# One step of a hybrid decoder layer: the page-score matmuls cut into halves, the scan blocks issued one projection earlier, and one wait of the attention transposes moved

## The chip, the core and the metric

The kernel runs on one core of one Trainium2 chip. The metric is the device time in microseconds of one launch, the median of several runs. A core has TensorE (PE, with its weight loads shown apart as PEld), VectorE (DVE), ScalarE (ACT), GpSimd (POOL) and SyncE (SP, which only starts transfers). Every engine works through its own list of instructions in order, and waits on semaphores for the others.

## What is computed

One inference step of a single decoder layer for two groups that share all weights: a prompt of 512 tokens, and 8 sampled sequences of one token each, with 2048 cached tokens in pages of 128. Everything is float32. Cut to what matters here:

```python
h = rmsnorm(x, norm_mix_pre)
q, kv, gn, u, gm = split(h @ w_in)              # 16 query heads, 3 x (K, V) of 4 heads, gates, 512 scan channels
o_cmp = attention over compressed blocks of 32 tokens
o_slc = attention over the 16 selected blocks of 64 tokens
o_win = attention over the last 512 tokens
y_s5, h_last = s5(u, h0)                        # complex linear recurrence, 32 groups x 64 states
m = sigmoid(g_a) * (o_nsa @ w_branch_nsa) + sigmoid(g_b) * (glu(gelu(y_s5)) @ w_branch_s5)
x = x + rmsnorm(m @ w_out)
x = x + rmsnorm(square(relu(rmsnorm(x) @ w_mlp_up)) @ w_mlp_down)
```

For the 8 sampled tokens the selected branch needs the scores of every query head against all 2048 cached keys of its sequence: `einsum('bqghd,bqgksd->bqghks', q, k_g)`. The change touches how these scores are made, and where pieces of the scan stand.

## The kernel before

The kernel is written engine by engine, with each engine's order laid down by hand; TensorE's order in the first 270 us comes from a list, `UNITS` (built by `projection_units`). The tokens stand side by side: 512 of the prompt and 8 of the samples, 520 columns in all, worked as two halves of 260.

**The units.** A unit of kind `gemm` multiplies one 128-column tile of `w_in` with all tokens: 8 chunks of K by 2 halves, 16 matmuls (L2174, in the helper `gemm`), into one of two pairs of PSUM banks; ACT copies the pair out (L1084), and `open_pair` makes TensorE wait until the pair that it used two units ago has been copied. Units `("tr", c, m)` transpose a finished K/V tile back into rows (L2152, five transposes), units `("y", ii)` make the scan's output for a quarter of the channels (L2253 to L2255), `("h0",)` transposes the samples' old states (two transposes, L2152) and `("st",)` the new states.

**The scan.** Behind a unit named in `ENDS_BEHIND`, TensorE makes the chunk ends of quarter ii (`chunk_ends`, 8 matmuls, L2286). For ii = 0 it waits there for `tables_done`, which DVE gives after its last table instruction (L1517); for ii > 0 it waits for `ends_free`, given when DVE has read the chunk ends of the quarter before (L1596). DVE then runs its scan block for the quarter (L1578 to L1609, about 11.5 us), at whose end `h_ready` allows the unit `("y", ii)`. DVE's first block also stands behind its page-row arithmetic (L1546 to L1551). ACT copies the channels into place for quarter ii behind the units in `COPIES_BEHIND` (L1049 to L1052).

**The page scores.** The pages' keys arrive in 16 pieces of 128 tokens by 8 page slots (`key_loads` on SP, L770, and indirect transfers on POOL, L935) in seven buffers `KL`. DVE transposes piece k in blocks of 32 by 32 into one half of `KT` (L1618, `keys(k)`), and TensorE multiplies two pieces at once with the masked queries `QM` of sequence b (`key_scores(b)`, L2302): 32 matmuls of 32 rows, 32 output rows and 512 columns, which sit on the 16 small tiles of the array, two to a tile, and accumulate in banks 4 to 7 over all 8 calls. DVE may overwrite a half of `KT` when the call before has ended (`k_done`). The 8 calls stand behind units named in `KEYS_BEHIND`: behind the second K/V projection, and then in seven of the eleven places behind a `tr` unit that another projection or `gn` follows, or behind the last `tr`. Such a stretch of one projection and one `tr`, with or without a call, is called a slot below.

SP also loads, between page keys, the weights and the position rows of the compression (`compression_weights`, L755 to L759, 1 KB pieces of 4-byte elements among them), once the fourth piece of keys has been transposed (`kt_ready` 4). Later pieces of keys wait for a buffer (`wait_key_buffer`).

**The prompt's attention** (430 to 610 us) is a list of 48 tasks. In step n TensorE makes the scores of task n (L2467), transposes the probabilities of task n - 2 (`probs`, L2152) and multiplies those of task n - 3 with the values (L2498, L2503). The transposes of head j = 0 go into bank 5, which ACT copies out (L1265, `at_a`); those of j = 1 into bank 6, which DVE copies out (L1862, `at_d`). POOL scales the probabilities of j = 0 (L709, `as_p`), DVE those of j = 1 (`as_pw`).

After that come the merge, the output projection and the MLP as Strassen-like products (L2620), which the change doesn't touch.

Of the kernel before, what the change touches and what calls it, by code (L numbers as in the profile page):

```python
# [18 lines left out]
NB = 8  # L19
# [130 lines left out]
def projection_units():  # L150
# [6 lines left out]
    q_units = {i: ("gemm", ("q", (i // 4,)), i % 4, P, ("q", i)) for i in range(8)}  # L157
    rest = [q_units[6], ("h0",), q_units[7], q_units[4], q_units[5], ("y", 0), q_units[0], ("y", 1), q_units[1],
            ("y", 2), q_units[2], ("y", 3), q_units[3], ("st",)]
    prev = None  # L160
# [16 lines left out]
def label(unit):  # L177
# [9 lines left out]
U_Y = [AT["y", ii] for ii in range(4)]  # L187
ENDS_BEHIND = [("q", 7), ("q", 4), ("y", 0), ("y", 1)]
COPIES_BEHIND = {("u", 3): 0, ("q", 6): 1, ("q", 7): 2, ("q", 4): 3}
NKU = 2 * NB  # L190
KEYS_BEHIND = {("kv", 0, 1): 0, ("tr", 0, 1): 1, ("tr", 0, 2): 2, ("tr", 1, 0): 3, ("tr", 1, 2): 4, ("tr", 2, 0): 5,
               ("tr", 2, 1): 6, ("tr", 2, 3): 7}
KV_TILES = [(c, m) for c in range(3) for m in range(4)]


def build(nc, a):
    with ExitStack() as ctx:
# [234 lines left out]
        KL += [R[:, c:c + 2048] for c in (4096, 6144, 8192)]  # L432
        KT = R[:, 10240:14336]
        QM = R[:, 14336:16384]
# [563 lines left out]
        def _(act):  # L998
# [166 lines left out]

            act.wait_ge(k_done, NB)
            act.wait_ge(s5_store, 32)
# [242 lines left out]
        def _(dve):  # L1410
# [201 lines left out]
            def keys(k):  # L1612

                dve.wait_ge(keys_sp[key_buffer(k)], key_count(k))
                dve.wait_ge(keys_pool[key_buffer(k)], key_count(k))
                if k >= 2:
                    dve.wait_ge(k_done, k // 2)
                V.transpose(KT[:, 2048 * (k % 2):2048 * (k % 2) + 2048], KL[key_buffer(k)]).then_inc(kt_ready, 1)  # L1618

# [81 lines left out]

            dve.wait_ge(k_done, NB)
            permute(0)
# [444 lines left out]
        def _(pe):  # L2148
# [140 lines left out]

            def key_scores(b):  # L2290

                if b == 0:
                    pe.wait_ge(qm_ready, 1)
                    pe.wait_ge(ends_free, 4)
                pe.wait_ge(kt_ready, 2 * b + 2)
                keys = KT.rearrange("p (x c) -> p x c", c=256)
                for dh in range(2):
                    for a4 in range(4):
                        rows = slice(32 * a4, 32 * a4 + 32)
                        for g in range(NG):  # L2300
                            c0 = 64 * g + 32 * dh
                            ins = M(PS[32 * g:32 * g + 32, 4 + a4, :], QM[rows, 256 * b + c0:256 * b + c0 + 32],  # L2302
                                    keys[rows, :, c0:c0 + 32], start=(b == 0 and dh == 0),
                                    stop=(b == NB - 1 and dh == 1))
                ins.then_inc(k_done, 1)

            for u, unit in enumerate(UNITS):
                projection(u, unit)
                if u - 1 in last_of.values():
                    pe.wait_ge(pair_full, u)  # L2310
                    pe.sem_inc(slab_used, 1)
                if label(unit) in ENDS_BEHIND:
                    chunk_ends(ENDS_BEHIND.index(label(unit)))
                if label(unit) in KEYS_BEHIND:
                    key_scores(KEYS_BEHIND[label(unit)])
            pe.wait_ge(pair_free, UA)
# [154 lines left out]
            def probs(n):  # L2471

                t, p, h, r, nx = TASKS[n]
                for j in range(2):
                    if n >= 1:
                        pe.wait_ge(at_d if j else at_a, n)
                    pe.wait_ge(as_pw if j else as_p, n + 1)
# [344 lines left out]
```

## Time and profile before

| what | value |
| --- | --- |
| runs (3) | 1264.34, 1274.24, 1276.32 us |
| median | 1274.24 us |
| the profiled execution's own time | 1274.24 us |
| its span (first to last instruction) | 1272.4 us |
| mean granted TensorE clock | 0.985 of full |
| TensorE busy | 1217.0 us |

The time of an execution is its span and 1.84 us around it. The profile is that of the execution that gave the median. In a row, a start is counted from the beginning of the span; "busy" sums an engine's instructions; a bracket tells how long the engine had stood idle before, and what released it. Each float32 matmul stands in the trace as two records (two passes), so 16 matmuls are "x32".

### The profile page before, as it was taken

How to read it: one execution, taken by the hardware profiler on the slowest of the kernel's cores; microseconds unless marked ns; L12 is line 12 of the kernel's file. 1: busy time of each engine (PE TensorE's matmuls, PEld its weight loads, DVE VectorE, ACT ScalarE, POOL GpSimd, SP SyncE). 2: the span in 40 equal slices, each digit the busy share in tenths (PEclk: the TensorE clock that was granted, in tenths of full speed). 3: DMA queues.
4: the chain of work that ended last, by engine and by line, in shares of the span. 5: the costliest groups of instructions: out<-in, count | busy, mean ns of one | idle time of the engine just before them, and what ended most of it. 6: DMA issues, size and time to landing. Idle time of an engine off the chain costs nothing.

```text
span 1272.4 us, 19477 instructions
## 1 busy us (share of the span) xinstructions
PE 1217.0 (96%) x7266; PEld 994.0 (78%) x7266; DVE 825.2 (65%) x1376; ACT 307.3 (24%) x728; POOL 337.8 (27%) x404
## 2 busy tenths in 40 slices
PE   5999999999998799999999999998999999999997
PEld 4888767778887465656888888887888888888886
DVE  6989431338987777878755664777664564566455
ACT  5484201120010656655211111131000000000002
POOL 5952343322220023222021121001121123413540
PEclk9999989989999899999999999999999999999999
DMA  9243555577666345335653231510311221131101
GB/s 259 51 139 127 179 139 152 158 267 263 241 250 237 93 121 165 115 104 156 239 165 93 89 116 67 210 72 17 131 68 66 97 102 66 67 132 66 67 1 67
DMA packets 122093, 166.03 MB, mean 130 GB/s; under 512 B 36448, under 2 KB 90528, under 8 KB 117648
## 3 DMA queue, kind: packets, MB, share of 16 engines
q1 hardware_dynamic: 103408, 104.72, 26.4%
q0 software_dynamic: 8080, 50.58, 11.1%
q10 hardware_dynamic: 10512, 9.49, 2.3%
q8 instruction: 58, 0.95, 0.3%
q14 instruction: 35, 0.29, 0.1%
HBM read 159.29 MB, written 13.84 MB: 136 GB/s over the span
## 4 chain that ended last, share of the span: by engine, by line
PE 86%; DVE 7%; ACT 3%; issue 2%; POOL 2%; DMA 0%; another core or an unknown queue 0%; ACTq 0%; DVEq 0%
PE PS L2620 47%; PE PS L2174 14%; PE PS L2350 10%; PE PS L2152 4%; PE PS L2467 2%; PE PS L2498 2%; PE PS L2302 2%; DVE small L1842 2%; POOL R L709 2%; PE PS L2531 1%; ACT KVU L1135 1%; DVE PS L1840 1%; PE PS L2329 1%; PE PS L2503 1%; DVE QO L1911 0%
## 5 line engine op out<-in xcount | busy, mean ns | idle before, releaser
L2174 PE MATMUL PS<-hT,stream 128*128 128x260 f32 (+1 forms) x800 | 184.6, 390 | 5.5 <-issue 3.0
L2174 PEld LDWEIGHTS PS<-hT,stream 128*128 128x128 f32 (+1 forms) x800 | 150.6, 191 | 39.9 <-issue 11.4
L2620 PE MATMUL PS<-R,stream 128*128 128x260 f32 x752 | 173.5, 382 | 0.0
L2620 PEld LDWEIGHTS PS<-R,stream 128*128 128x128 f32 x752 | 142.8, 190 | 21.9
L2620 PE MATMUL PS<-R 128*128 128x260 f32 x592 | 135.7, 383 | 0.0
L2620 PEld LDWEIGHTS PS<-R 128*128 128x128 f32 x592 | 112.1, 190 | 17.8 <-DVE R L1894 0.9
L2350 PE MATMUL PS<-R 128*128 128x256 f32 (+1 forms) x544 | 121.9, 386 | 3.8 <-DVE R L1666 2.4
L2350 PEld LDWEIGHTS PS<-R 128*128 128x128 f32 x544 | 103.8, 200 | 19.0 <-DVE R L1666 2.8
L2620 PE MATMUL PS<-R,QO 128*128 128x260 f32 x496 | 113.8, 383 | 1.4 <-DVE QO L1894 1.4
L1982 DVE TENSOR_TENSOR R<-PS,R 128x260 f32<-128x260 f32 x100 | 42.4, 426 | 100.9 <-PE PS L2620 99.6
L2620 PEld LDWEIGHTS PS<-R,QO 128*128 128x128 f32 x496 | 93.8, 190 | 16.8 <-DVE QO L1894 2.2
L1982 DVE TENSOR_TENSOR KVU<-PS,KVU 128x260 f32<-128x260 f32 x92 | 39.2, 426 | 95.3 <-PE PS L2620 88.2
L2620 PE MATMUL PS<-hT,stream 128*128 128x260 f32 (+2 forms) x408 | 96.1, 379 | 0.6 <-ACT R L1289 0.6
L1666 DVE STREAM_TRANSPOSE R<-stream 128x2048 f32<-128x2048 f32 (+1 forms) x34 | 75.2, 2233 | 16.6 <-PE PS L2302 6.9
L2620 PEld LDWEIGHTS PS<-hT,stream 128*128 128x128 f32 x408 | 76.4, 193 | 12.1 <-ACT R L1289 0.8
L935 POOL DMA_INDIRECT R<-in_cache_kv_slc,row_kv x56 | 54.1, 966 | 107.1 <-DVE R L1618 59.4
L2152 PEld LDWEIGHTS PS<-consts,R 128*128 128x128 f32 (+3 forms) x465 | 51.0, 142 | 39.1 <-issue 31.5
L1329 ACT ACTIVATE R<-PS 128x260 f32<-128x260 f32 x50 | 19.4, 387 | 248.2 <-PE PS L2620 248.2
L709 POOL TENSOR_SCALAR R<-R,small 128x512 f32<-128x512 f32 (+3 forms) x64 | 48.1, 755 | 116.6 <-DVE small L1849 116.6
L1618 DVE STREAM_TRANSPOSE R<-R 128x2048 f32<-128x2048 f32 x14 | 31.6, 2293 | 68.4 <-PE PS L2302 67.2
L2152 PE MATMUL PS<-consts,R 128*128 128x128 f32 (+3 forms) x465 | 65.4, 281 | 10.3 <-POOL R L709 6.7
L1272 ACT ACTIVATE R<-PS,small 128x512 f32<-128x512 f32 (+3 forms) x128 | 65.9, 526 | 9.2 <-DVE small L1842 8.3
(450 smaller groups left out, 1847.6 us busy)
## 6 DMA issues: line engine op xcount, KB each, us to landing
stream<-in_cache_kv_slc SPq DMA_DIRECT2D x128, 128.0 KB, 2.1
stream<-in_w_mlp_up SPq DMA_DIRECT2D x8, 2048.0 KB, 8.4
stream<-in_w_mlp_down SPq DMA_DIRECT2D x8, 2048.0 KB, 8.7
stream<-in_w_in SPq DMA_DIRECT2D x4, 2048.0 KB, 11.3
stream<-in_state_kv_win SPq DMA_DIRECT2D x16, 512.0 KB, 5.9
stream<-in_w_in SPq DMA_DIRECT2D x8, 1024.0 KB, 21.2
out_kv_win_sample<-in_state_kv_win POOLq DMA_DIRECT2D x1, 8176.0 KB, 43.7
R<-in_cache_kv_slc SPq DMA_DIRECT2D x56, 128.0 KB
```

Source lines behind the costliest of these rows:

```text
L709: return eng.tensor_scalar(S, S, ainv[:, k:k + 1], gtm[:, t, col:col + 1], ALU.mult, ALU.mult)
L935: pool.indirect_dma_start(key_pages(k)[:, x, :], None, slc_rows, bass.IndirectOffsetOnAxis(ap=row_kv[:, at:at + 1], axis=0)).then_inc(keys ...
L1272: ins = nc.scalar.activation(PP[:, n % 2, j, c0:c0 + P * (t + 1)], score_block(n, j, c0), ACT.Exp, bias=amx[:, k:k + 1], accum_out=asm[:, ...
L1618: V.transpose(KT[:, 2048 * (k % 2):2048 * (k % 2) + 2048], KL[key_buffer(k)]).then_inc(kt_ready, 1)
L1666: V.transpose(ROWST[:, w % 3, 0:256 * ns].rearrange("p (s x) -> p s x", x=256), slab(s)[:, 0:512 * ns].rearrange("p (s k x) -> p k s x", k ...
L1842: V.reduce_max(amx[:, k:k + 2 * nx], S[:, :, 0:P * (t + 1)], AX, negate=True).then_inc(as_max, 1)
L1982: V.tensor_tensor(to, product_of(w, i), other, ALU.add).then_inc(pr_added, 1)
L2152: return nc.tensor.transpose(out, in_, ident[0:rows, 0:rows])
L2174: ins = M(pair(u)[0:w, hf, 0:HALF], lhs[k], rhs[k][:, HALF * hf:HALF * hf + HALF], start=(k == 0), stop=(k == n - 1))
L2302: ins = M(PS[32 * g:32 * g + 32, 4 + a4, :], QM[rows, 256 * b + c0:256 * b + c0 + 32], keys[rows, :, c0:c0 + 32], start=(b == 0 and dh == ...
L2350: ins = M(out, w1c[:, kind, x, :], rhs, start=(x == 0), stop=(x == 7))
L2620: ins = M(product_of(w, i)[:, c0:c1], lhs[:, k, :], rhs[:, k, c0:c1], start=(k == 0), stop=(k == nk - 1))
```

## The change

- In `projection_units` the scan's output units `("y", ii)` each stand one projection earlier: y0 behind one projection after q7 instead of two. The last two query projections, q2 and q3, now follow each other behind y3.
- `ENDS_BEHIND` puts the chunk ends of quarter 0 behind `("h0",)` and those of quarter 1 behind `("q", 7)`; those of quarters 2 and 3 stay behind `("y", 0)` and `("y", 1)`.
- `key_scores` takes one piece k of 256 columns instead of two: 16 calls of 32 matmuls, each into its half of the banks' columns. `KEYS_BEHIND` puts two calls into four slots and one into eight, so that each slot behind a `tr` has at least one. A call waits for its own transpose alone, and DVE's transpose of piece k for the call on piece k - 2 (`k_done >= k - 1`).
- `KT` becomes a list of its two halves, in the same place. ACT and DVE wait for 16 calls instead of 8 at the end.
- In `probs` TensorE waits for both copies of the task before (`at_a` and `at_d`) ahead of the transposes of j = 0, where it waited for `at_d` only ahead of j = 1.

```diff
--- before.py
+++ after.py
@@ -155,8 +155,8 @@
     head += [("ft", 0, q) for q in range(2)] + [("kt",)] + [("ft", 1, q) for q in range(2)] + u_tiles[3:]
 
     q_units = {i: ("gemm", ("q", (i // 4,)), i % 4, P, ("q", i)) for i in range(8)}
-    rest = [q_units[6], ("h0",), q_units[7], q_units[4], q_units[5], ("y", 0), q_units[0], ("y", 1), q_units[1],
-            ("y", 2), q_units[2], ("y", 3), q_units[3], ("st",)]
+    rest = [q_units[6], ("h0",), q_units[7], q_units[4], ("y", 0), q_units[5], ("y", 1), q_units[0], ("y", 2),
+            q_units[1], ("y", 3), q_units[2], q_units[3], ("st",)]
     prev = None
     for c in range(3):
         for m in range(4):
@@ -185,11 +185,12 @@
 U_KT = AT["kt",]
 U_H0 = AT["h0",]
 U_Y = [AT["y", ii] for ii in range(4)]
-ENDS_BEHIND = [("q", 7), ("q", 4), ("y", 0), ("y", 1)]
+ENDS_BEHIND = [("h0",), ("q", 7), ("y", 0), ("y", 1)]
 COPIES_BEHIND = {("u", 3): 0, ("q", 6): 1, ("q", 7): 2, ("q", 4): 3}
 NKU = 2 * NB
-KEYS_BEHIND = {("kv", 0, 1): 0, ("tr", 0, 1): 1, ("tr", 0, 2): 2, ("tr", 1, 0): 3, ("tr", 1, 2): 4, ("tr", 2, 0): 5,
-               ("tr", 2, 1): 6, ("tr", 2, 3): 7}
+KEYS_BEHIND = {("kv", 0, 1): (0, 1), ("tr", 0, 1): (2,), ("tr", 0, 2): (3,), ("tr", 0, 3): (4, 5), ("tr", 1, 0): (6,),
+               ("tr", 1, 1): (7,), ("tr", 1, 2): (8, 9), ("tr", 1, 3): (10,), ("tr", 2, 0): (11,),
+               ("tr", 2, 1): (12, 13), ("tr", 2, 2): (14,), ("tr", 2, 3): (15,)}
 KV_TILES = [(c, m) for c in range(3) for m in range(4)]
 
 
@@ -430,7 +431,7 @@
 
         KL = [KVU[:, 2080:4128], KVU[:, 0:2048], R[:, 0:2048], R[:, 2048:4096]]
         KL += [R[:, c:c + 2048] for c in (4096, 6144, 8192)]
-        KT = R[:, 10240:14336]
+        KT = [R[:, c:c + 2048] for c in (10240, 12288)]
         QM = R[:, 14336:16384]
         QMD = R[:, 14336:16416].rearrange("p (b c) -> p b c", c=256 + HPG)
         XT = QO[:, 6224:8272].rearrange("p (s c) -> p s c", s=4)
@@ -1163,7 +1164,7 @@
                     toeplitz()
 
 
-            act.wait_ge(k_done, NB)
+            act.wait_ge(k_done, NKU)
             act.wait_ge(s5_store, 32)
             for a4 in range(4):
                 ins = nc.scalar.activation(SAT[:, a4], PS[:, 4 + a4, :].rearrange("p (x t) -> p x t", t=32), ACT.Copy)
@@ -1614,8 +1615,8 @@
                 dve.wait_ge(keys_sp[key_buffer(k)], key_count(k))
                 dve.wait_ge(keys_pool[key_buffer(k)], key_count(k))
                 if k >= 2:
-                    dve.wait_ge(k_done, k // 2)
-                V.transpose(KT[:, 2048 * (k % 2):2048 * (k % 2) + 2048], KL[key_buffer(k)]).then_inc(kt_ready, 1)
+                    dve.wait_ge(k_done, k - 1)
+                V.transpose(KT[k % 2], KL[key_buffer(k)]).then_inc(kt_ready, 1)
 
             def masked_queries():
 
@@ -1699,7 +1700,7 @@
                 V.reduce_max(BMX[:, 16 * half:16 * half + 16],
                              SA[:, 1024 * half:1024 * half + 1024].rearrange("p (j t) -> p j t", t=SELB), AX)
 
-            dve.wait_ge(k_done, NB)
+            dve.wait_ge(k_done, NKU)
             permute(0)
             permute(1)
             V.memset(vc[:, NB, :], 0.0).then_inc(vc_zero, 1)
@@ -2287,21 +2288,22 @@
                                 UC[:, i, NB:UCW], start=True, stop=True)
                 ins.then_inc(ends_full, 1)
 
-            def key_scores(b):
-
-                if b == 0:
+            def key_scores(k):
+
+                b, cols = k // 2, slice(256 * (k % 2), 256 * (k % 2) + 256)
+                if k == 0:
                     pe.wait_ge(qm_ready, 1)
                     pe.wait_ge(ends_free, 4)
-                pe.wait_ge(kt_ready, 2 * b + 2)
-                keys = KT.rearrange("p (x c) -> p x c", c=256)
+                pe.wait_ge(kt_ready, k + 1)
+                keys = KT[k % 2].rearrange("p (x c) -> p x c", x=8)
                 for dh in range(2):
                     for a4 in range(4):
                         rows = slice(32 * a4, 32 * a4 + 32)
                         for g in range(NG):
                             c0 = 64 * g + 32 * dh
-                            ins = M(PS[32 * g:32 * g + 32, 4 + a4, :], QM[rows, 256 * b + c0:256 * b + c0 + 32],
-                                    keys[rows, :, c0:c0 + 32], start=(b == 0 and dh == 0),
-                                    stop=(b == NB - 1 and dh == 1))
+                            ins = M(PS[32 * g:32 * g + 32, 4 + a4, cols], QM[rows, 256 * b + c0:256 * b + c0 + 32],
+                                    keys[rows, :, c0:c0 + 32], start=(k == 0 and dh == 0),
+                                    stop=(k == NKU - 1 and dh == 1))
                 ins.then_inc(k_done, 1)
 
             for u, unit in enumerate(UNITS):
@@ -2311,8 +2313,8 @@
                     pe.sem_inc(slab_used, 1)
                 if label(unit) in ENDS_BEHIND:
                     chunk_ends(ENDS_BEHIND.index(label(unit)))
-                if label(unit) in KEYS_BEHIND:
-                    key_scores(KEYS_BEHIND[label(unit)])
+                for k in KEYS_BEHIND.get(label(unit), ()):
+                    key_scores(k)
             pe.wait_ge(pair_free, UA)
 
 
@@ -2471,9 +2473,10 @@
             def probs(n):
 
                 t, p, h, r, nx = TASKS[n]
+                if n >= 1:
+                    pe.wait_ge(at_a, n)
+                    pe.wait_ge(at_d, n)
                 for j in range(2):
-                    if n >= 1:
-                        pe.wait_ge(at_d if j else at_a, n)
                     pe.wait_ge(as_pw if j else as_p, n + 1)
                     for i, x, j_, c0 in softmaxes(n):
                         if j_ == j:
```

TensorE's order at the first place, the head of the scan. L2152 with KVU is `("h0",)`, L2174 a projection, L2286 the chunk ends, L2253 to L2255 `("y", 0)`. Before:

```order
L2152 MATMUL PS<-consts,KVU 128x128 x2
L2174 MATMUL PS<-hT,stream 128x260 x16
L2286 MATMUL PS<-QO,R 128x136 x8
L2174 MATMUL PS<-hT,stream 128x260 x16
L2286 MATMUL PS<-QO,R 128x136 x8
L2174 MATMUL PS<-hT,stream 128x260 x16
L2253 MATMUL PS<-QO,R 128x136
```

And now (the same lines stand one further down in the file here):

```order
L2153 MATMUL PS<-consts,KVU 128x128 x2
L2287 MATMUL PS<-QO,R 128x136 x8
L2175 MATMUL PS<-hT,stream 128x260 x16
L2287 MATMUL PS<-QO,R 128x136 x8
L2175 MATMUL PS<-hT,stream 128x260 x16
L2254 MATMUL PS<-QO,R 128x136
```

The first chunk ends now follow the two transposes of `("h0",)` at once, and `("y", 0)` has one projection less ahead of it.

TensorE's order at the second place, the first slots with page scores (L2302 before, L2304 now), from the two projections ahead of the first call on. Before:

```order
L2174 MATMUL PS<-hT,stream 128x260 x32
L2302 MATMUL PS<-R 32x512 x32
L2152 MATMUL PS<-consts,QO 128x128 x4
L2152 MATMUL PS<-consts,QO 8x128
L2174 MATMUL PS<-hT,stream 128x260 x16
L2152 MATMUL PS<-consts,QO 128x128 x4
L2152 MATMUL PS<-consts,QO 8x128
L2302 MATMUL PS<-R 32x512 x32
L2174 MATMUL PS<-hT,stream 128x260 x16
```

And now:

```order
L2175 MATMUL PS<-hT,stream 128x260 x32
L2304 MATMUL PS<-R 32x256 x64
L2153 MATMUL PS<-consts,QO 128x128 x4
L2153 MATMUL PS<-consts,QO 8x128
L2175 MATMUL PS<-hT,stream 128x260 x16
L2153 MATMUL PS<-consts,QO 128x128 x4
L2153 MATMUL PS<-consts,QO 8x128
L2304 MATMUL PS<-R 32x256 x32
L2175 MATMUL PS<-hT,stream 128x260 x16
```

Each call has as many matmuls as before, with half the columns; the first place holds two calls, the second one.

## Rows read from the trace of the kernel before

**Rows 1.** The page: busy time (share of the span) and instructions of each engine.

```profile
PE 1217.0 (96%) x7266; PEld 994.0 (78%) x7266; DVE 825.2 (65%) x1376; ACT 307.3 (24%) x728; POOL 337.8 (27%) x404
```

**Rows 2.** Waits of PE, 60 to 275 us: the one row of L2302 (total, times, longest).

```profile
PE PS L2302 <- issue: 2.7, 3, 1.5
```

**Rows 3.** Timeline of PE and DVE, 66 to 89 us: start, us, engine, line, operation.

```profile
66.86 0.39 PE L2152 MATMUL PS<-consts,KVU 128*128 128x128 f32 x2
67.71 7.28 PE L2174 MATMUL PS<-hT,stream 128*128 128x260 f32 x32 [0.47 <-ACT QO L1084]
68.82 0.68 DVE L1517 TENSOR_TENSOR R<-R,KVU 128x512 f32<-128x512 f32 x1
...
74.83 2.02 PE L2286 MATMUL PS<-QO,R 128*128 128x136 f32 x16
76.68 7.18 PE L2174 MATMUL PS<-hT,stream 128*128 128x260 f32 x32
76.88 0.31 DVE L1589 COPY small<-PS 128x32 f32<-128x32 f32 x2 [3.00 <-PE PS L2286]
...
87.74 0.18 DVE L1609 COPY small<-R 128x8 f32<-128x8 f32 x1
...
88.36 0.30 DVE L1589 COPY small<-PS 128x32 f32<-128x32 f32 x2
```

**Rows 4.** Busy time by stretch: PE, PEld, DVE, ACT, POOL, then PEclk, DMA share, GB/s.

```profile
858.94:861.16 2.22, 0.01 (x2) 0.01 (x1) 2.15 (x5) 2.12 (x8) 0.00 (x0) 1.00 0.00 0
861.42:864.83 3.41, 3.41 (x14) 2.85 (x13) 2.06 (x4) 2.36 (x6) 0.00 (x0) 0.50 0.00 0
191.22:193.34 2.12, 0.01 (x2) 0.00 (x1) 0.00 (x0) 0.60 (x1) 1.51 (x3) 1.00 0.58 162
193.34:196.75 3.41, 3.41 (x16) 2.97 (x17) 0.00 (x0) 0.74 (x2) 0.47 (x1) 1.00 0.48 122
```

**Rows 5.** Timeline of PE, 193 to 212 us: a slot with a call, then one without.

```profile
193.34 7.28 PE L2174 MATMUL PS<-hT,stream 128*128 128x260 f32 x32 [2.12 <-issue]
...
201.09 2.35 PE L2302 MATMUL PS<-R 32*32 32x512 f32 x64
203.38 7.28 PE L2174 MATMUL PS<-hT,stream 128*128 128x260 f32 x32
210.49 0.71 PE L2152 MATMUL PS<-consts,KVU 128*128 128x128 f32 x5
211.35 0.93 PE L2174 MATMUL PS<-hT,stream 128*128 128x260 f32 x3
```

**Rows 6.** Timeline of PE, 172 to 191 us: the third call and what follows.

```profile
172.72 1.13 PE L2302 MATMUL PS<-R 32*32 32x512 f32 x29
...
178.45 2.92 PE L2302 MATMUL PS<-R 32*32 32x512 f32 x32 [1.53 <-issue]
181.31 9.37 PE L2174 MATMUL PS<-hT,stream 128*128 128x260 f32 x32
```

**Rows 7.** Busy time by stretch, columns as in rows 4, two stretches before 181 us.

```profile
141.00:147.00 6.00, 5.12 (x23) 4.00 (x22) 1.98 (x11) 0.41 (x1) 2.31 (x3) 1.00 0.96 366
...
172.70:178.50 5.80, 2.96 (x34) 0.66 (x34) 0.00 (x0) 0.93 (x3) 3.78 (x4) 1.00 0.85 186
```

**Rows 8.** Timeline of the attention, 478.5 to 479.3 us.

```profile
478.54 0.58 POOL L709 TENSOR_SCALAR R<-R,small 128x256 f32<-128x256 f32 x1
...
478.62 0.67 DVE L1862 COPY R<-PS 128x512 f32<-128x512 f32 x1
...
479.26 1.07 PE L2152 MATMUL PS<-consts,R 128*128 128x128 f32 x8 [0.17 <-POOL R L709]
```

**Rows 9.** Timeline of PE ahead of the first call, and DVE behind a later one.

```profile
136.64 8.38 PE L2174 MATMUL PS<-hT,stream 128*128 128x260 f32 x37 [0.26 <-ACT QO L1084]
...
152.15 2.35 PE L2302 MATMUL PS<-R 32*32 32x512 f32 x64
...
203.58 4.50 DVE L1618 STREAM_TRANSPOSE R<-R 128x2048 f32<-128x2048 f32 x2 [16.25 <-PE PS L2302]
```

## The prediction

> **What bounds the kernel now.** I read the page's busy times first: TensorE is busy for 1217.0 of 1272.4 us [rows 1]. Then its waits from 60 to 275 us, the stretch in which most of the change lies. The reader is to see there what is missing: a wait of L2302, the page scores, on DVE's transposes. The one row of L2302 has 2.7 us, all of it "issue" [rows 2]. The timeline says the same from DVE's side: a pair of transposes (4.50 us) runs right behind a call, after DVE has stood idle for 16.25 us [rows 9]. So TensorE sets the time here, and DVE, ACT and POOL have slack. A finer exchange between DVE and TensorE has nothing to win at the scores; what counts is whether TensorE gets more work or new waits.
>
> **Part 1, chunk ends behind h0.** Moved: 8 matmuls (16 records), and their cost stays. What is new is the moment at which they wait for `tables_done`. The two transposes of `("h0",)` run from 66.86 to 67.25, and DVE's last table instruction, L1517, ends at 68.82 + 0.68 = 69.50 [rows 3]; with some 0.2 us for the semaphore TensorE starts at about 69.7. It stands 2.45 us, where before it stood 0.47 us for ACT's copy [rows 3], which is over by then: +2.0 us. Queued behind the waiting matmuls is everything else of TensorE, q7 first, whose operands are there. Below, this can't be under 69.50 - 67.71 = 1.8 us unless DVE gets faster; above, 2.5 us if nothing of the old wait is covered.
>
> Does the earlier start give anything back? DVE is ready for its first scan block at 76.88 - 3.00 = 73.88 instead of starting at 76.88, and a block hands over its states 87.74 + 0.18 - 76.88 = 11.0 us after its start [rows 3]. So h_ready 1 comes at 84.9. TensorE, with chunk ends at 69.7 (76.68 - 74.83 = 1.85 us [rows 3]), q7 (7.1), chunk ends of quarter 1 (1.85) and q4 (7.1), reaches y0 at 87.6. No wait on h_ready, then. DVE's blocks follow each other in 88.36 - 76.88 = 11.5 us [rows 3]; TensorE's round is a projection (7.1), a unit y (12 matmuls of the same form as the 8 of the chunk ends, so about 2.8) and chunk ends (1.85), 11.8 us, and loses nothing to them in the later quarters either. All the projections have still to be made, so TensorE comes out of the scan late by the 2.0 us. DVE's three us earlier, and the page keys loaded earlier for it, end in slack.
>
> **Part 2, the clock.** The new idle time of 2.45 us has a price of its own. Where TensorE stood 2.22 us (858.94), the next 3.41 us were granted half the clock, 1.2 GHz; where it stood 2.12 us (191.22), they had the full one [rows 4]. Half the clock over 3.41 us loses 1.7 us. 2.45 is above both, so I count +1.7; the low end is 0.
>
> **Part 3, 16 calls of 256 columns.** Removed: 8 calls of 512 columns. Added: 16 of 256, each again with 32 matmuls. A call takes 203.38 - 201.09 = 2.29 us on TensorE, from its first matmul to the next projection's [rows 5]. A pass of 260 columns in a projection takes 7.11 / 32 = 0.222 us (203.38 to 210.49) [rows 5]; 512 columns are thus 0.437 us, and each of the 16 small tiles makes 4 such passes in a row (2 matmuls of 2 passes): 1.75 us. The remaining 0.54 us don't depend on the columns: the fill and end of the array and the gap between the passes. A call of half the columns then takes 0.87 + 0.54 = 1.41 us. Sixteen: 22.6; eight before: 18.3; +4.3 us. One thing comes back: a slot without a call takes 211.35 - 203.38 = 7.97 us, one with a call 10.04 - 2.29 = 7.75 beside the call [rows 5]; the 0.22 us are TensorE's wait for ACT's copy, which a call covers. Four slots get their first call: -0.9. Together +3.4 us. Ends: a half call costs no more than half (0, so -0.9 in all), or as much as a whole one (8 x 2.29 - 0.9 = +17.4). I take 3.4, since the passes of rows 5 are the nearest rows for the part that scales.
>
> The Trainium skill (TensorEngine Tiling (Array Packing), Instruction Overhead) puts about 60 cycles on each matmul, whatever its size. An estimate from it is 0.1 us of fixed time in a call's four passes instead of 0.54; by it part 3 would be -0.1 us instead of +3.4, and the whole sum 4.6. The call of rows 5 holds five times that beside its passes, so I go by the row.
>
> DVE is no bound with the finer exchange: a transpose is 2.25 us (4.50 for two [rows 9]), a slot at least 7.75 + 1.41 = 9.2. The two calls of one slot need pieces whose predecessors were multiplied a slot ago.
>
> **Part 4, the wait in the attention.** `probs` now waits for DVE's copy ahead of j = 0. What hides it today is the wait for POOL: at 479 us POOL ends at 479.12, DVE's copy at 479.29, and TensorE has begun at 479.26 [rows 8]. With the new wait and the same 0.14 us from POOL's end to TensorE's start it begins at 479.43: +0.17. Of 47 such starts 5 are like this one; 10 more have DVE's copy ending 0.10 us before TensorE's start (+0.04 each); in the others it ended earlier. Sum 1.3 us; I count +1.0, since part of a step's delay goes into waits for POOL that follow. Queued behind it are the values of the task before, for whose copies ACT waits. Ends: 0, and 47 x 0.17 = 8.0 us.
>
> **Sum.** 2.0 + 1.7 + 3.4 + 1.0 = +8.1 us against the profiled execution's own 1274.24 us (span 1272.4 and 1.84 around it), which is also the median of the runs: 1282.3 us.
>
> **What is uncertain about before.** TensorE's third call is torn: 29 records from 172.72 on, the bulk of the rest only at 178.45 after idle times put down to "issue", and the projection behind it takes 9.37 instead of 7.28 us [rows 6]. From 172.72 to 193.34 [rows 5, 6] TensorE does a call and then one projection with its transposes and no call, in 20.6 us; at the normal pace that is 2.29 + 7.97 = 10.3 us. So 10.3 us are lost. Another 1.3 us go between 136.64 and the first call at 152.15 [rows 9] (two projections, 14.2 us). In both stretches the DMA engines are at 0.96 and 0.85 [rows 7]. In the second, the compression's weights, with their 4-byte pieces, run beside POOL's key transfers. Now a transpose waits for single calls, so POOL's piece 8, whose buffer piece 5's transpose frees, starts about a slot later, behind most of these weights. This can loosen the jam or only move it. Runs of before are 12 us apart too, as much as this jam is worth. I leave it in the forecast, for the weights still start with the fourth transpose, beside POOL's piece 7.
>
> **Rivals.**
> - *The jam dissolves.* For: fewer key transfers beside the weights; the fastest run of before is 10 us below the median. Against: DMA's other load is the same. It gives 8.1 - 10.3 - 1.3 = -3.5: 1270.7 us.
> - *Columns alone count, and no half clock follows.* A half call costs half (part 3: -0.9), the clock stays (0), and 2.0 + 1.0 remain: +2.1, 1276.3 us. For: the calls' small tiles overlap, and two calls in a row may hide each other's ends. Against: the 0.54 us of rows 5.
> - *Slower: the calls are bound by their instructions.* A call is 128 instructions, loads and matmuls, whatever its columns. If it keeps 2.29 us, part 3 is 17.4 instead of 3.4, and the sum 22.1: 1296.3 us. For: the third call shows a call held up between its instructions while the array has nothing to do [rows 6]. Against: part 3 finds 1.75 of 2.29 us in the passes. It decides from 1.7 us per call: then the sum passes 12.7 us.
> - *It doesn't do what it says:* a `kt_ready` that comes late for single calls. If each of the 12 places waited out one transpose, that would be 12 x 2.25 = 27 us more, 1309 us. DVE's 16 us of idle [rows 9] speak against it.
>
> **How the numbers follow.** Forecast 0.45, jam dissolved 0.25, columns alone 0.14, calls bound by instructions 0.12, the last rival and others 0.04. About 1% (12.7 us) is what a measurement of this kernel can tell from no change. Within it lie the forecast, the columns and the jam's case, less their tails through the runs' own spread: 0.71. Slower: the instructions' case and the forecast's upper tail, 0.20. Faster: the jam's lower tail, 0.09. The forecast's own range is 1277 to 1288. The range to give reaches down to the jam's case with its spread, 1268, and up to most of the way to the instructions' case, 1293.
>
> **What would show it.** Right: an idle of about 2.4 us of TensorE at 67 us, half the clock behind it, y0 at 87.6, calls of about 1.4 us, and no wait of the calls on DVE; the attention (430 to 610) about 1 us longer. Wrong: a call at 1.1 or 2.3 us; the clock full after 67 us; a third or fourth call that isn't torn at 172 to 181 us, or a jam in another place; a wait on h_ready at a unit y.

## The result, and the profile after

The changed kernel takes 1287.37 us (median of 4 runs, 1282.97 to 1292.34), the kernel before 1271.32 us in its 4 runs: 16 us apart. The 18 executions of the changed kernel on record have a median of 1290.7 us, and the ratio on record is 1.0155, interval [1.0119, 1.0192], so about +20 us, between 15 and 24. The forecast was 1282.3 us with 1268 to 1293 around it. The time lies in the range, but the likeliest case, a change within 1%, didn't come, and the rise is 2 to 2.5 times the sum of +8.1 us. The profiled execution of the changed kernel took 1290.65 us with a span of 1288.9 us; that is 16.5 us more than the span before, and the rows below come from it.

Engine totals on the page, against [rows 1], are the first thing to read:

```profile
PE 1226.6 (95%) x7778; PEld 1003.0 (78%) x7778; DVE 825.0 (64%) x1376; ACT 307.2 (24%) x728; POOL 337.9 (26%) x404
```

TensorE has 512 more matmul records and 9.6 us more busy time. The other 6.9 us of the span are time in which it stands. Three waits of PE from 60 to 290 us say where (total, times, longest), against [rows 2]:

```profile
PE PS L2304 <- issue: 5.0, 9, 1.3
PE PS L2175 <- ACT QO L1085: 3.6, 1, 3.6
PE PS L2287 <- issue: 2.4, 1, 2.4
```

L2287 is the wait for the tables that part 1 forecast. L2175, a projection that waits 3.6 us for ACT, is in no step of the prediction. L2304, the page scores, had 2.7 us under "issue" and now has 5.0. The timeline of PE shows the three places, first the one at 67 us (start, us, engine, line, operation, idle before):

```profile
67.32 0.39 PE L2153 MATMUL PS<-consts,KVU 128*128 128x128 f32 x2
70.14 3.71 PE L2287 MATMUL PS<-QO,R 128*128 128x136 f32 x16 [2.43 <-issue]
...
140.04 0.60 PE L2153 MATMUL PS<-consts,small 128*128 128x128 f32 x4
144.20 15.98 PE L2175 MATMUL PS<-hT,stream 128*128 128x260 f32 x64 [3.56 <-ACT QO L1085]
160.11 2.75 PE L2304 MATMUL PS<-R 32*32 32x256 f32 x128
162.80 0.77 PE L2153 MATMUL PS<-consts,QO 128*128 128x128 f32 x5
```

The 16 records of the chunk ends take 3.71 us instead of 2.02 [rows 3]: half the clock. At 140 us TensorE has sent its last transpose and stands for 3.56 us; the 64 records behind it take 15.98 us. ACT's row for the copy that TensorE waits for:

```profile
143.54 0.60 ACT L1085 ACTIVATE QO<-PS 128x520 f32<-128x520 f32 x1 [9.71 <-remote]
```

ACT had stood for 9.71 us, and starts 2.9 us after TensorE's last record ends (140.04 + 0.60). It copies the projection that ended just before those transposes, and had nothing else to do: the result came late. The same stretches as busy time (PE, PEld, DVE, ACT, POOL, then PEclk, DMA share, GB/s) show the clock (1.00 is 2.4 GHz, 0.50 is 1.2 GHz):

```profile
70.04:73.40 3.36, 3.26 (x14) 3.29 (x15) 2.77 (x6) 3.29 (x6) 2.33 (x3) 0.50 0.19 64
140.64:144.20 3.56, 0.00 (x0) 0.00 (x1) 0.02 (x1) 0.66 (x2) 0.55 (x1) 1.00 0.21 74
144.20:147.60 3.40, 3.40 (x10) 2.77 (x11) 3.17 (x18) 0.57 (x4) 0.00 (x0) 0.64 0.82 260
```

The calls themselves, whole ones and one of two torn ones:

```profile
171.05 1.50 PE L2304 MATMUL PS<-R 32*32 32x256 f32 x64
172.48 7.28 PE L2175 MATMUL PS<-hT,stream 128*128 128x260 f32 x32
...
200.37 0.86 PE L2304 MATMUL PS<-R 32*32 32x256 f32 x27
...
205.11 2.06 PE L2304 MATMUL PS<-R 32*32 32x256 f32 x34 [1.27 <-issue]
207.10 8.69 PE L2175 MATMUL PS<-hT,stream 128*128 128x260 f32 x32
```

A single call takes 172.48 - 171.05 = 1.43 us, two in a row 162.80 - 160.11 = 2.69. The third call of before was torn [rows 6]; now the fifth place (200.37) and the eighth are. That one's records, from 236.02 to the next projection:

```profile
236.02 0.69 PE L2304 MATMUL PS<-R 32*32 32x256 f32 x26
...
240.63 0.53 PE L2304 MATMUL PS<-R 32*32 32x256 f32 x1 [1.04 <-issue]
...
242.62 1.67 PE L2175 MATMUL PS<-hT,stream 128*128 128x260 f32 x3
```

Stage by stage, the span's 16.5 us are:
- From the transposes at 66.86 (now 67.32) to the first call at 152.15 (now 160.11): 85.29 against 92.79 us, +7.5. Of these 1.96 are the wait for the tables (2.43 less 0.47), 1.7 its half clock, 3.3 the late result (3.56 less 0.26) and 1.8 the half clock behind that (15.98 less 14.2 for two projections), less the 1.3 us that before lost there [rows 9].
- From the first call to the compression (271.51, now 288.35): 119.36 against 128.24 us, +8.9. The two torn calls last 6.73 and 6.60 us instead of 1.43, and the one at 200.37 has a projection of 8.69 instead of 7.28 behind it: 11.9 us, with 2.4 more for the projection behind the other. Before lost 10.3 us in its one jam [rows 5, 6]. The other 4.9 us are work and smaller losses; a pair of traces without the hold-ups sizes them below.
- The rest: +0.5 us ahead of 66.86, -0.4 behind the compression's start, where the half clock falls in other places.

### The profile page after: what moved, and what is told of

Its sections match the earlier page's. It is cut to its first block, busy times and chain, and to the rows that moved or that the text cites. A ratio compares the mean times of both kernels' runs of the same rounds, so it can differ in the third digit from the quotient of the medians.

```text
span 1288.9 us, 20454 instructions
## 1 busy us (share of the span) xinstructions
PE 1226.6 (95%) x7778; PEld 1003.0 (78%) x7778; DVE 825.0 (64%) x1376; ACT 307.2 (24%) x728; POOL 337.9 (26%) x404
## 4 chain that ended last, share of the span: by engine, by line
PE 86%; DVE 8%; ACT 3%; issue 2%; another core or an unknown queue 1%; DMA 0%; POOL 0%; ACTq 0%; DVEq 0%
PE PS L2623 47%; PE PS L2175 14%; PE PS L2352 9%; PE PS L2153 4%; PE PS L2304 2%; PE PS L2469 2%; PE PS L2501 2%; DVE small L1843 2%; PE PS L2534 1%; DVE PS L1841 1%; DVE R L1863 1%; ACT KVU L1136 1%; PE PS L2331 1%; PE PS L2287 1%
## 5 line engine op out<-in xcount | busy, mean ns | idle before, releaser
L2175 PE MATMUL PS<-hT,stream 128*128 128x260 f32 (+1 forms) x800 | 187.4, 395 | 5.1 <-ACT QO L1085 3.6
L2175 PEld LDWEIGHTS PS<-hT,stream 128*128 128x128 f32 (+1 forms) x800 | 153.2, 194 | 37.1 <-issue 4.9
L2352 PE MATMUL PS<-R 128*128 128x256 f32 (+1 forms) x544 | 119.0, 379 | 3.8 <-DVE R L1667 2.4
L936 POOL DMA_INDIRECT R<-in_cache_kv_slc,row_kv x56 | 54.1, 966 | 110.3 <-DVE R L1619 65.9
L1330 ACT ACTIVATE R<-PS 128x260 f32<-128x260 f32 x50 | 19.4, 388 | 251.2 <-PE PS L2623 251.2
L2153 PE MATMUL PS<-consts,R 128*128 128x128 f32 (+3 forms) x465 | 64.6, 279 | 11.9 <-DVE R L1863 7.2
```

Of the source, the lines that this page charges most:

```text
L936: pool.indirect_dma_start(key_pages(k)[:, x, :], None, slc_rows, bass.IndirectOffsetOnAxis(ap=row_kv[:, at:at + 1], axis=0)).then_inc(keys ...
L2153: return nc.tensor.transpose(out, in_, ident[0:rows, 0:rows])
L2175: ins = M(pair(u)[0:w, hf, 0:HALF], lhs[k], rhs[k][:, HALF * hf:HALF * hf + HALF], start=(k == 0), stop=(k == n - 1))
L2352: ins = M(out, w1c[:, kind, x, :], rhs, start=(x == 0), stop=(x == 7))
```

## The experiments

All twelve kernels were timed beside the kernel before, and the ratios are to that. E1 to e4, e5 to e8, e9 to e11, and e12 ran on four chips, where before had medians of 1269.66, 1274.8, 1270.03 and 1269.4 us; a change in us below is the ratio's. E7 and e8 leave something of the computation out.

**E1, only the new order and the new places of the chunk ends** (whole calls, old waits in the attention).

```diff
-    rest = [..., q_units[4], q_units[5], ("y", 0), q_units[0], ("y", 1), q_units[1], ...]
+    rest = [..., q_units[4], ("y", 0), q_units[5], ("y", 1), q_units[0], ("y", 2), ...]
-ENDS_BEHIND = [("q", 7), ("q", 4), ("y", 0), ("y", 1)]
+ENDS_BEHIND = [("h0",), ("q", 7), ("y", 0), ("y", 1)]
```

> Only the new order of the scan's units and chunk ends; page scores and probs as before. Theory (the order costs what the trace of the changed kernel shows of it): an idle time of TensorE of 2.4 us at 67.7 us with half the clock behind it (+2.0 and +1.7 us), and one of 3.6 us at about 140 us ahead of the first K/V projection (+3.3 and up to +1.7 us for the clock): +5 to +9 us against before. Rival (the late result at 140 us is an accident of one execution, or comes from the page scores): the idle time at 140 us is missing, +3 to +4 us.

1279.7 us, ratio 1.0066 [1.0040, 1.0092]: +8.4 us. Its waits of PE from 60 to 290 us:

```profile
PE PS L2286 <- DVEq L1540: 4.2, 1, 4.2
PE PS L2174 <- ACT QO L1084: 3.5, 1, 3.5
```

The late result at 140 us is there without half calls, so it doesn't need them. The clock differs from the changed kernel's: the wait for the tables has the half clock behind it here too (its 16 records take 3.54 us), but the 64 records behind the late result take 14.29 us, the full clock.

**E2, only the half calls** (`KEYS_BEHIND`, `KT` in two pieces, `key_scores(k)`).

> Only the 16 calls of 256 columns in the new places; order and probs as before. Theory A (fixed cost of a call): untorn calls of 1.43 us, two in a row 2.7 us, +3 to +4 us. Theory B (more calls in more places are torn by whatever tears the third call of before): two or three calls with records 0.7 us apart, each 3 to 5 us longer and mostly half the clock behind it: +8 to +12 us in all.

1279.88 us, ratio 1.0075 [1.0049, 1.0102]: +9.5 us, against 3.4 for part 3. Two calls are torn, one of them here:

```profile
192.92 0.69 PE L2304 MATMUL PS<-R 32*32 32x256 f32 x27
194.06 0.41 PE L2304 MATMUL PS<-R 32*32 32x256 f32 x2 [0.45 <-issue]
195.49 0.41 PE L2304 MATMUL PS<-R 32*32 32x256 f32 x2 [1.01 <-issue]
```

**E3, only the wait in the attention** (both `wait_ge` ahead of the loop over j).

> Only the wait for both copies ahead of the transposes of j = 0. Theory (the price of the semaphore after DVE's copy, where that ends last): the stretch of the attention 1 to 2 us longer, +1 to +2 us in all. Rival (a late start is caught up by the waits for POOL behind it): 0 within 1 us; and if each of the 47 starts paid, +8 us.

1271.36 us, ratio 1.0012 [0.9995, 1.0029]: +1.5 us, not told apart from nothing. The wait has changed its releaser, not its size. Waits of PE from 450 to 620 us, first of before, then of e3:

```profile
PE PS L2152 <- POOL R L709: 6.7, 19, 0.5
```

```profile
PE PS L2152 <- DVE R L1862: 6.0, 15, 0.5
PE PS L2152 <- POOL R L709: 1.2, 4, 0.3
```

The traces size it. From the first to the last matmul of one form with the values (L2498 in before, L2499 here) the attention takes 157.3 us in before and 157.9 in e3:

```profile
L2498 PE MATMUL PS<-R,KVU x544: 272/273/431, 452.5 to 609.8; 128*64 128x128 f32 x149, 128*64 128x256 f32 x33
```

```profile
L2499 PE MATMUL PS<-R,KVU x544: 272/273/431, 449.5 to 607.4; 128*64 128x128 f32 x149, 128*64 128x256 f32 x33
```

**E4, the 16 half calls, two in a row at the 8 old places.**

```diff
+KEYS_BEHIND = {("kv", 0, 1): (0, 1), ("tr", 0, 1): (2, 3), ("tr", 0, 2): (4, 5), ("tr", 1, 0): (6, 7), ...}
```

> The 16 calls of 256 columns, but always two in a row in the eight places of before; order and probs as before. Theory A (fixed cost of a call): 8 x (2.7 - 2.29) = +3.3 us. Theory B (places and times of the calls decide how many are torn): as many torn calls as before (one or two), so +3 to +4 us here and 5 us or more less than with the new places.

1277.38 us, ratio 1.0058 [1.0038, 1.0078]: +7.4 us. That is more than either theory gave. Eight pairs of 2.69 us are 3.2 us more than eight calls of 2.29. The trace accounts for the rest in part only: the third place, torn in before, is held up here as well, by one long wait, and loses about as much:

```profile
177.07 4.82 PE L2303 MATMUL PS<-R 32*32 32x256 f32 x128 [4.63 <-remote]
```

**E5, only the new `ENDS_BEHIND`** (the order as before).

> The chunk ends in the places of the change (behind h0 and q7), the units y where they were before; scores and probs as before. Theory (two separate losses in the new order): the wait for the tables at 66 to 70 us and the half clock behind it stay (+3 to +4 us), and the idle time of 3.5 us at 140 us is gone, since q2 and q3 don't stand together behind y3. Rival (the late result at 140 us hangs on the shifted time, not on the units): it is there again, +7 to +9 us as in the run with the whole order.

1279.33 us where before stands at 1274.8 on that chip, ratio 1.0032 [1.0003, 1.0061]: +4.1 us. The wait for the tables is 4.13 us here. The late result appears too, at another place and shorter, so it doesn't hang on the new places of the units y either:

```profile
124.38 2.97 PE L2174 MATMUL PS<-hT,stream 128*128 128x260 f32 x6 [2.74 <-ACT QO L1084]
```

**E6, e1 with GpSimd's key pieces from 4 on held back until the scan is done.** In e1 and in the changed kernel GpSimd sends the transfers of pieces 4 to 6 (L935, L936) right ahead of the hole at 140 us:

```diff
+                if k == 4:
+                    pool.wait_ge(pair_full, AT["st",] + 1)
                 wait_key_buffer(pool, k)
```

> The whole new order, scores and probs as before, and GpSimd's key transfers of pieces 4 to 6 held until the unit st, so that none runs beside q2, q3 and st. Theory P (those transfers hold up TensorE's results): no idle time of 3.5 us at 140 us, 3 to 5 us faster than the run with the whole order, if the keys come in time. Rival (they have no part in it): the same idle time at 140 us, and the time of that run, within 2 us.

1283.17 us, ratio 1.0066 [1.0040, 1.0091], as e1. The hole at 140 us is gone, and others have come where the transfers now run:

```profile
154.30 0.38 PE L2176 MATMUL PS<-hT,stream 128*128 128x260 f32 x1 [1.72 <-issue]
155.74 1.58 PE L2176 MATMUL PS<-hT,stream 128*128 128x260 f32 x5 [1.06 <-issue]
```

The hold-up goes with the transfers, and it hits projections too: it isn't a matter of small tiles. The 3 to 5 us that theory P promised weren't won, as the loss moved along.

**E7 and e8, before and the changed kernel without those transfers.** The odd pages of key pieces 4 to 15 aren't loaded, so half of these keys aren't the cache's; the instructions of TensorE, DVE and ACT stay, but DVE no longer waits for these pages.

```diff
-            for k in range(NKU):
+            for k in range(4):
                 wait_key_buffer(pool, k)
```

> The kernel before without GpSimd's transfers of the odd page slots of pieces 4 to 15: these keys are left out, and the scores are made of what lies in their buffers. Theory P (the jam needs GpSimd's transfers): the torn third call and the idle times behind it are gone, 8 to 11 us faster than before. Rival Q (the weights in 4-byte pieces alone, or TensorE's own instruction supply): the third call is torn as before, within 3 us of before.

> The changed kernel without GpSimd's transfers of the odd page slots of pieces 4 to 15 (left out as in e7). Theory P: no torn calls and no late result at 140 us, so only the fixed costs of the change remain against e7: 3.7 for the tables and the clock, 3.4 for the calls, 1 to 2 for probs, 8 to 9 us. Rival Q: torn calls stay, and the distance between the two stays at 16 us.

E7: 1262.36 us, ratio 0.9895 [0.9859, 0.9930]. E8: 1269.83 us, 0.9953 [0.9931, 0.9975]. No call is torn in either, and no result is late. The distance between the two medians falls from 16 to 7.5 us. One call of e8 is slow, 3.35 us; e12 comes back to it. All waits of PE that e8 has from 60 to 290 us:

```profile
PE PS L2288 <- issue: 2.7, 1, 2.7
PE PS L2353 <- ACT small L1110: 1.1, 1, 1.1
PE PS L2176 <- ACT QO L1085: 0.3, 1, 0.3
```

**E9 and e11, all pages of pieces 4 to 15 loaded by SyncE**, in the kernel before and in the changed one; nothing left out. GpSimd's share of these pages goes, and DVE waits for SyncE's alone.

```diff
-                    for x in range(0, 8, 2):
+                    for x in range(0, 8, 2 if k < 4 else 1):
```

> Nothing is left out: SyncE loads every page of key pieces 4 to 15, GpSimd none of them. Theory (GpSimd's indirect transfers hold up TensorE's instructions; without them before stood at 1262.4 us with half these keys unread): the torn call and the idle at 172 to 181 us are gone. SyncE has 48 more transfers to issue, at about 1.2 us each 58 us, against some 45 us that it waits between 100 and 290 us when it has only its own, so it falls behind by 10 to 15 us near the compression's weights; how much of that reaches TensorE is open: 1262 to 1278 us, I take 1268. Rival (the keys' bytes beside the weights are the load, whoever asks for them): torn calls stay, 1270 to 1278 us, and TensorE's idle at the calls is again put down to issue.

> The changed kernel with all pages of key pieces 4 to 15 loaded by SyncE; nothing left out. Theory (fixed cost of the change about 7.5 us, the rest of its 16 us from GpSimd's transfers): 7 to 9 us above e9, with calls of 1.4 to 1.5 us and only the idle of about 2.5 us at 67 us. Rival (the new pace costs 16 us by itself): 14 to 18 us above e9.

E9: 1291.93 us, ratio 1.0168 [1.0143, 1.0194]; e11: 1297.71 us, 1.0212 [1.0193, 1.0231]. E9 misses its range of 1262 to 1278 us by 14 us, since SyncE falls further behind than I had reckoned. The waits of PE in e9 show a new bound, the keys themselves:

```profile
PE PS L2303 <- DVE R L1619: 24.3, 3, 11.5
```

And the queue of SyncE from 100 to 290 us, first two rows of e7, then all of e9, has lost every wait for DVE's transposes (L755 and L769), 21.6 us in all:

```profile
SPq L769 <- DVE R L1619: 13.4, 2, 6.7
SPq L755 <- DVE R L1619: 8.2, 1, 8.2
```

```profile
SPq L783 <- PEq L2312: 17.1, 1, 17.1
SPq L647 <- PE PS L2287: 15.3, 1, 15.3
```

The torn calls are gone all the same. E11 is 5.8 us over e9, less than the 7 to 9 expected and far from the rival's 14 to 18; but TensorE's waits for the keys, 24.3 us in e9, are 21.6 in e11, so this pair doesn't show the change's cost cleanly.

**E10 and e12, GpSimd loads its pages of all 16 pieces with plain transfers**, in the kernel before and in the changed one. It first waits for the table of pages, then reads each page number into a register, where before the transfer took one row index per partition; nothing left out.

```diff
-                    pool.indirect_dma_start(key_pages(k)[:, x, :], None, slc_rows, ...)
+                    v = pool.value_load(pages[0:1, at:at + 1], ...)
+                    pool.dma_start(key_pages(k)[:, x, :], slc[DynSlice(v, 1)] ... [:, 0:256])
```

> Nothing is left out: GpSimd still loads the odd page slots of all key pieces, but with plain transfers whose page number it reads from the table into a register, not with indirect ones. Theory A (it is the indirect form that holds others up): the torn call goes, 1262 to 1266 us. Theory B (it is GpSimd's queue and the descriptors it writes, whatever the form): the torn call stays, 1269 to 1275 us. I lean to B, 0.6.

> The changed kernel with GpSimd's key pieces loaded by plain transfers, as in e10; nothing left out. Theory (the change itself costs about 7.5 us, what it costs beyond that comes from GpSimd's indirect transfers): the ratio to before is 0.992 to 1.001, some 7 to 8 us over e10's 0.9933, so about 1267 to 1270 us where before stands at 1272; in the profile the idle of 2.5 us at 67 us with the half clock behind it, no idle of 3.6 us at 140 us, no torn call. Rival (the new order and the half calls cost 16 us of their own): 1.003 to 1.007.

E10: 1260.64 us, ratio 0.9933 [0.9916, 0.9950], the fastest kernel of the study that leaves nothing out. E12: 1269.69 us, 0.9997 [0.9980, 1.0015]. Against my leaning it is the indirect form that matters, not GpSimd's queue. The difference between the two ratios is 0.0064 of 1270, 8.1 us; the two intervals together leave it open by some 3 us. GpSimd's own rows, in the kernel before, then in e10:

```profile
172.76 0.95 POOL L935 DMA_INDIRECT R<-in_cache_kv_slc,row_kv  x1 [0.30 <-issue]
174.01 0.95 POOL L935 DMA_INDIRECT R<-in_cache_kv_slc,row_kv  x1 [0.30 <-issue]
```

```profile
172.34 0.54 POOL L937 DMA_DIRECT2D R<-in_cache_kv_slc  x1 [0.90 <-issue]
174.06 0.54 POOL L937 DMA_DIRECT2D R<-in_cache_kv_slc  x1 [1.19 <-issue]
```

The bytes are the same and come at nearly the same pace, one transfer in 1.25 us against one in 1.15 to 1.7; only the form differs. TensorE's timeline in e10 has no hole over 1.1 us from 60 to 250 us, and the third call, torn in before, is whole:

```profile
170.35 2.35 PE L2304 MATMUL PS<-R 32*32 32x512 f32 x64
172.62 7.28 PE L2176 MATMUL PS<-hT,stream 128*128 128x260 f32 x32
```

One call of e12 is still slow, 3.33 us instead of 1.49, and that is where GpSimd's first indirect transfers of another kind run, the compressed rows. The same call is slow in every kernel with half calls (3.35 in e8, 3.37 in the changed one), and in before and e10 the last whole call, which meets these transfers, takes 2.95 and 2.90 us instead of 2.35. No run takes these transfers away, so this is a coincidence in time that fits:

```profile
250.91 3.33 PE L2306 MATMUL PS<-R 32*32 32x256 f32 x64
```

```profile
250.81 1.05 POOL L946 DMA_INDIRECT stream<-in_cache_kv_cmp,row_cmp  x1 [19.57 <-PEq L2315]
```

The Trainium skill (DMA: Bandwidth & Descriptors, SWDGE vs HWDGE vs iDMA) sends plain transfers to SyncE or ScalarE and keeps GpSimd for irregular ones. These are plain since the page number is a scalar, and by that rule they belong on SyncE, as in e9. Here e9 took 1291.9 us and e10 1260.6, because SyncE's queue has no time left at this stage (e9's rows above) and GpSimd's has.

## Why the prediction was half right

**Part 1, the wait for the tables: right in place, nearly in size.** 2.43 us of idle against 2.45 forecast; the chunk ends start at 70.14, 69.7 forecast plus the 0.46 us by which this execution is late at that point. In e1 and e5 TensorE came there earlier and stood 4.15 and 4.13 us, so the size hangs on the execution. The first unit y started at 89.57 us; the forecast of 87.6 had left part 2's 1.7 us out of it. No unit y shows a wait on h_ready.

**Part 2, the half clock: it came in this execution by luck.** The hole of 2.43 us was followed by 1.2 GHz, and the 16 records took 3.71 us. But behind 2.46 us in e11, 2.56 in e6, 2.67 in e8 and 2.83 in e12 they took 2.09 us, at the full 2.4 GHz:

```profile
69.00 2.09 PE L2288 MATMUL PS<-QO,R 128*128 128x136 f32 x16 [2.67 <-issue]
```

So the length of the idle time alone doesn't decide it, and the 1.7 us, taken from two rows on either side of 2.2 us, were a term to be given a chance (one in five, by these five traces), not to be added whole.

**Part 3, the calls: the price was right.** 1.43 us for a single half call and 1.35 for one of two in a row, against 1.41. Twelve places cost 8 x 1.43 + 4 x 2.69 = 22.2 us, against 22.6. The Trainium skill's rule (TensorEngine Tiling (Array Packing), Instruction Overhead), from which the prediction estimated 0.1 us of fixed time, would have given a call of 0.97 us; the measured calls leave 0.48 to 0.56 us beside the 0.87 us of passes, so it doesn't hold here, and the row of the trace was the better guide. From the first call to the compression the clean pair e10 and e12 differ by (267.43 - 153.55) - (259.33 - 149.78) = 4.3 us, and e7 and e8 by as much; 3.4 were forecast. By the measured calls part 3 is 22.2 - 18.3 - 0.9 = 3.0 us, and the other 1.3 are the slow call at 250.91 (1.8 us more) less what e10's last call loses (0.6).

**Part 4, the attention: half the size.** The time of e3 can't tell, as its interval holds 0, 1.0 and 1.5 us. The traces can: from the first to the last L2498 it is 157.3 us in before and 157.4 in e7 and e10, and 157.9 in e3, e8 and the changed kernel and 157.8 in e12, so +0.5 us instead of +1.0.

**The sum is near what the change itself costs, partly by luck.** 8.1 us forecast; 7.5 us between e7 and e8, 8.1 us between e10 and e12. But no half clock followed in the profiled executions of e8 and e12. Between the traces of e7 and e8 the stretch from the transposes of `("h0",)` to the first call grows by (152.59 - 65.94) - (151.19 - 67.16) = 2.6 us (2.0 + 1.7 forecast), the calls' stretch by 4.3 (3.4) and the attention by 0.5 (1.0): 7.4 us in all. The term of the clock that isn't there is made up for by terms that were too small.

**The step that failed is the one on the scan and the jam.** The prediction says that TensorE "comes out of the scan late by the 2.0 us", and of the jam at 172 us "I leave it in the forecast". Both took the hold-ups of before as a constant. They aren't: GpSimd's indirect transfers hold up others, and what they cost depends on what runs beside them. The new order put a result that TensorE needs at once beside them at 140 us (e1: 3.5 us; in the changed kernel 3.6 and 1.8 us of half clock behind it). With half calls two calls were torn instead of one: 11.9 + 2.4 us lost against 10.3, 4.0 of the 4.6 us by which the key stage grew beyond the 4.3 us of the clean pair. Half calls alone (e2) and the order alone (e1) cost 9.5 and 8.4 us, against 3.4 and 3.7 forecast; with e3's 1.5 that is 19.4 us, about the whole. That the measured time lies in the range, and even in the forecast's own 1277 to 1288, is luck: the upper part was there for a half call as dear as a whole one, which didn't come, and hold-ups that the sum left constant filled it. The rival "the jam dissolves" was on the right object with the wrong sign. Its reason, fewer transfers beside the weights, doesn't carry: e10 has the same bytes and no jam, and the hole at 140 us came at a DMA share of 0.21.

What was shown: with the indirect form of the key transfers gone there is no torn call and no late result, in the kernel before and in the changed one, with the same bytes at the same pace. The traces also say why two calls are torn now. GpSimd sends four transfers for each piece whose buffer comes free. A call on two pieces, or two calls in a row, frees two pieces and sets off a series of eight, which lasts 9.7 us. In before the next call mostly comes two slots later, when the series is over; only the third (172.72) falls into one, 167.75 to 177.46. In the changed kernel the next slot always has a call, and behind the pairs at 189.59 and 225.45 it falls into the series. The fifth place, at 200.37, has this series (first and last transfer) around it:

```profile
194.37 0.95 POOL L936 DMA_INDIRECT R<-in_cache_kv_slc,row_kv  x1 [5.04 <-DVE R L1619]
...
203.14 0.95 POOL L936 DMA_INDIRECT R<-in_cache_kv_slc,row_kv  x1 [0.30 <-issue]
```

In before, the changed kernel, e1, e2, e4, e5 and e6, nine calls fall due inside such a series, and all nine are torn or held up; outside none is torn. Behind a single piece the series of four is over 0.2 us or more before the next call. In e10 and e12 five calls fall inside a series of plain transfers, and all five are whole, as here in e12:

```profile
222.10 1.49 PE L2306 MATMUL PS<-R 32*32 32x256 f32 x64
```

```profile
216.80 0.54 POOL L938 DMA_DIRECT2D R<-in_cache_kv_slc  x1 [5.20 <-issue]
...
230.70 0.54 POOL L938 DMA_DIRECT2D R<-in_cache_kv_slc  x1 [0.62 <-issue]
```

That it is the pairs and not the half calls as such is read from these traces; no run places single half calls so that none meets a series of eight.

What stays open: by what way these transfers hold TensorE up (its supply of instructions, or the way of the results' semaphores), and why projections in the same series mostly run through. In the torn call of e2 the records come singly, 1.43 us apart (194.06, 195.49), beside transfers 1.25 us apart; that is a likeness, not a proof.

## What to carry to other kernels

Idle time that the profile puts down to "issue" or "remote" has a cause somewhere; leave it out of a forecast as a constant only when you know the cause, for an edit nearby can double it. Look then at what GpSimd sends in that stretch, and whether an edit moves work into it. Where a gather needs only one index per transfer, use a plain transfer with the index in a register: here that was worth 0.7%, about what the change costs by itself. A matmul call on small tiles has a fixed part, here 0.5 us a call; halving its columns costs that once more.

## What the runs showed of the hardware that was not expected

- Indirect transfers of GpSimd, 128 KB each and 1.25 us apart, hold up TensorE's matmuls and the arrival of their results: single holes of 0.3 to 4.6 us, 5 us for a torn call. All nine calls on small tiles that fell due inside a series of eight were hit. The plain form gains 0.0067 of 1270, 8.5 us, in the kernel before, and 0.0158, 20 us, in the changed one. Their rows are 0.95 us long, the plain ones 0.54.
- At the same place of the program an idle time of 2.43 us had half the clock behind it, and idle times of 2.46, 2.56, 2.67 and 2.83 us in four other kernels hadn't.
- The news of a result can be late: 2.9 us from TensorE's last record to ACT's start, both idle, at a DMA share of 0.21.
